# Moving the weight split into the scan steps, and reordering work around the first norms

### What is the reference?

```python
def rmsnorm(x, w):
    y = x * lax.rsqrt(jnp.mean(x * x, axis=-1, keepdims=True) + EPS)
    return y * w

def gla_chunk_scan(q, k, v, logg, s0):          # chunks of 64 tokens, both directions
    def step(s, inp):
        qc, kc, vc, gc = inp
        b = jnp.cumsum(gc, axis=-2)
        b_last = b[..., -1:, :]
        qb, kb = qc * jnp.exp(b), kc * jnp.exp(-b)
        a = jnp.where(mask, qb @ kb.T, 0.0)
        o = qb @ s + a @ vc
        kd = kc * jnp.exp(b_last - b)
        return jnp.exp(b_last) * s + kd.T @ vc, o
    ...
# GLA output: rms_norm(o, g_head) per head, times silu(r), then @ w_out
mod = silu(c) @ w_mod[i] + b_mod[i]             # shift, scale and gate of each layer's norms
```

### What does the change do?

In the GLA scan the split of the next block moves from the end of a head into its steps: ScalarE copies both halves after the first decays of a head, VectorE subtracts one half in step 3 and one in step 4. The scaling of the normed outputs moves from VectorE to ScalarE, and the head's norm weight (now a column) joins VectorE's gating. At the start, eight matmuls of zeros run before the sums and 18 small ones after them, VectorE squares half of x, the first block is split in two halves that take turns with the normed x, and TensorE starts on the first half. In the first norm of layer 0, the conditioning rows are copied before x is rewritten. The last conditioning sums of the first block's layer come one `xbc` block later.

```diff
@@ TensorE
-        pe.wait_ge(*R.next("lo_ready"))
+        if halves:
+            pe.wait_ge(R.sems["low_half"], 1)
+        else:
+            pe.wait_ge(*R.next("lo_ready"))
...
+                    if halves and c == 0 and k == kc // 2:
+                        pe.wait_ge(*R.next("lo_ready"))
...
-                if mod_last(*mod):
+                if mod_last(*mod) and what != "xbc":
                     mod_sums(plain_blocks(mod[0]) + mod[1], mod[0], bank[5])
+            if (what, number) == ("xbc", 6):
+                mod_sums(MODU - 1, 0, bank[5])
...
+    pe.wait_ge(R.sems["dve_step"], 3)
+    zeros = b.cond[:].rearrange("p k s -> p (k s)")
+    for _ in range(8):
+        mm(bank[7][:, 0:S], zeros[:, 0:P], zeros[:, 0:S], start=True, stop=True)
     pe.wait_ge(R.sems["first_loaded"], 32)
-    for c in range(KC):
+    for c in range(KC // 2):
         pe.wait_ge(*R.next("square_ready"))
-        mm(bank[4][:, 0:S], ones, b.part[c % 4][:, 0:S], start=(c == 0), stop=(c == KC - 1)) \
-            .then_inc(*R.made("first_summed" if c < KC - 1 else "sum_ready"))
+        mm(bank[4][:, 0:S], ones, b.part[c][:, 0:S], start=(c == 0), stop=False)
+        pe.wait_ge(R.sems["own_square"], c + 1)
+        last = mm(bank[4][:, 0:S], ones, half_of(b.sg, c), start=False, stop=(c == KC // 2 - 1))
+    last.then_inc(*R.made("sum_ready"))
     g["norms"] += 1
-    stage(6, b.xn1, S, fresh=True)
+    for _ in range(18):
+        mm(bank[7][:, 0:P], ones, ones, start=True, stop=True)
+    unit(b.xn1, S, fresh=True, halves=True)
+    mods(0, 1, bank[5], mod_first(0, 0))
+    stage(5, b.xn1, S)
@@ ScalarE
-    for c in range(KC):
-        if c >= 4:
-            act.wait_ge(*R.next("first_summed"))
-        fn(b.part[c % 4][:, 0:S], b.x[:, c, 0:S], ACT.Square).then_inc(*R.made("square_ready"))
-    R.next("first_summed", 3)
-    rstd_of(S, D)
-    split()
+    for c in range(KC // 2):
+        fn(b.part[c][:, 0:S], b.x[:, c, 0:S], ACT.Square).then_inc(*R.made("square_ready"))
+    rstd_of(S, D)
+    split_half(0)
     for c in range(KC):
+        if c == 2:
+            split_half(1)
         part(b.xn1[0][:, c, :], width=S)
...
             fn(b.small[:, 32 + at:34 + at], b.small[:, 16 + at:18 + at], ACT.Exp, scale=-0.5) \
-                .then_inc(*R.made("osq_ready"))
+                .then_inc(*R.made("act_step"))
+            act.wait_ge(*R.own("act_step"))
+            for tt in range(2):
+                last = fn(b.go[:, 2 * half + tt, :], bank[6 + half][:, tt * DV:(tt + 1) * DV], ACT.Identity,
+                          scale=b.small[:, 32 + at + tt:33 + at + tt])
+            last.then_inc(*R.made("o_taken"))
...
                 decays(h + 1, 0)
+                split_half(0)
+                split_half(1)
                 turned(h + 1, 0)
...
                 output_gate(h + 1, 1)
-                split()
                 g["taken"] += 1
@@ VectorE
     def norm1(name, dst=None):
...
-            if name == "norm1" and c == 4:
-                split()
+            if name == "norm1" and c in (2, 4):
+                split_half(c // 4, "low_half")
...
     dve.wait_ge(R.sems["x_loaded"], 16)
+    for c in range(KC // 2):
+        chunk_of_x = b.x[:, KC // 2 + c, 0:S]
+        ttn(half_of(b.sg, c), chunk_of_x, chunk_of_x, ALU.mult).then_inc(*R.made("own_square"))
...
         second_half(KC - 1)
+        if ahead:
+            take_rows(bank[5])
+            take_mods(i + 1, which * GAPM, GAPM, bank[5])
         if i == 0 and which == 0:
             dve.wait_ge(R.sems["final_inverse"], 1)
             for c in range(KC):
                 stt(b.x[:, c, 0:S], b.x[:, c, 0:S], vec("final", c), b.sg[0][:, 0:S], ALU.mult, ALU.mult) \
                     .then_inc(*R.made("norm_input"))
             dve.wait_ge(*R.own("norm_input"))
-        if ahead:
-            take_rows(bank[5])
-            take_mods(i + 1, which * GAPM, GAPM, bank[5])
...
-        def scale_output(h, half):
-            dve.wait_ge(*R.next("osq_ready"))
-            for tt in (2 * half, 2 * half + 1):
-                col = 32 + 4 * h + tt
-                last = stt(b.go[:, tt, :], bank[6 + half][:, (tt % 2) * DV:(tt % 2 + 1) * DV],
-                           b.small[:, col:col + 1], b.vec[:, gh:gh + DV], ALU.mult, ALU.mult)
-            last.then_inc(*R.made("o_taken"))
...
-            ttn(r, turn_bank[:, o:o + n], r, ALU.mult).then_inc(*R.made("ot_taken"))
+            stt(r, turn_bank[:, o:o + n], vec("g_head", gi * DV // P + c), r, ALU.mult, ALU.mult) \
+                .then_inc(*R.made("ot_taken"))
...
                 if s == 0:
                     if ahead:
                         log_gate(h + 1, 0)
-                    if h:
-                        scale_output(h - 1, 0)
...
                     take_gate(h, 1)
+                    split_half(0)
                 elif s == 4:
                     if ahead:
                         log_gate(h + 1, 1)
-                    if not last_layer:
-                        scale_output(h, 1)
+                    split_half(1)
...
                 elif ahead:
                     take_gate(h + 1, 0)
                     take_weights(h + 1, 1)
-                    split()
                     g["taken"] += 1
-                else:
-                    split()
-        scale_output(GH - 1, 0)
```

More of the change, by code:

```diff
@@ L83 @@
     ("pw2_b", KC), ("g_q", 1), ("g_k", 1), ("c", 2 * KC), ("dt_b", SSM_HEADS), ("a_log", SSM_HEADS),
-    ("g_head", 2 * DV)])
+    ("g_head", 2 * DV // P)])
 CST, NCST = layout([("ident", P), ("ones", P), ("tri", P), ("blocks", P), ("causal", GCH), ("anticausal", GCH),
@@ L176 @@
     "rope_loaded", "keys_swapped", "result_ready", "stored",
-    "cond_ready", "mod_ready", "mod_taken", "mod_rows", "mod_rows_taken", "vmod_loaded0", "vmod_loaded1", "mod_multiplied", "group_summed", "group_rows", "group_ready", "half_ready", "stream_ready", "stream_hi", "hi_ready", "lo_ready", "chunk_ready", "chunk_taken", "part_ready", "part_hi", "part_lo",
+    "cond_ready", "mod_ready", "mod_taken", "mod_rows", "mod_rows_taken", "vmod_loaded0", "vmod_loaded1", "mod_multiplied", "group_summed", "group_rows", "group_ready", "half_ready", "own_square", "low_half", "stream_ready", "stream_hi", "hi_ready", "lo_ready", "chunk_ready", "chunk_taken", "part_ready", "part_hi", "part_lo",
     "dve_step", "act_step", "norm_input", "square_ready", "square_summed", "sum_ready", "stat_read", "rstd_ready",
@@ L185 @@
     "zg_ready", "z_ready", "zlog_ready", "cum_ready", "expb_ready", "gaps_ready", "kd_exp", "kd_ready",
-    "kdt_ready", "kdt_taken", "att_ready", "att_taken", "s_ready", "s_taken", "o_ready", "o_taken", "osq_ready",
+    "kdt_ready", "kdt_taken", "att_ready", "att_taken", "s_ready", "s_taken", "o_ready", "o_taken",
     "ot_ready", "ot_taken", "tapw_ready", "strips_ready", "strips_taken", "strips_joined",
@@ L471, in square_of, with half_of @@
     return b.part[(0, 1, 3)[c % 3]][:]
+def half_of(pair, n):
+    return pair[n // 2][:, (n % 2) * S:(n % 2 + 1) * S]
 def gates_of(b, n):
@@ L625, in unit @@
     def unit(x, t, kc=KC, k0=0, tokens_out=False, fresh=False, single=False,
-             between=None):
+             between=None, halves=False):
         s = g["unit"] % SPL
-        pe.wait_ge(*R.next("lo_ready"))
+        if halves:
+            pe.wait_ge(R.sems["low_half"], 1)
+        else:
+            pe.wait_ge(*R.next("lo_ready"))
         for c in range(1 if single else 2):
@@ L1381, in split_half @@
             act.wait_ge(R.sems[f"raw_loaded{pos % RAW}"], 16 * (pos // RAW + 1))
-            act.wait_ge(*R.next("chunk_ready", 2, "hl_free"))
+            if u >= SPL:
+                act.wait_ge(*R.next("chunk_ready", 2, "hl_free"))
         nc.scalar.copy(b.whi[u % SPL][:, rows, :], b.raw[pos % RAW][:, rows, :]) \
@@ L1965, in parts @@
             part(pair[0][:, c, 0:t], pair[1][:, c, 0:t], width=t)
-    R.next("square_ready", KC)
+    R.next("square_ready", KC // 2)
     parts(KC, b.xn1, S)
@@ L2077, in split, with split_half @@
         g["unit"] += 1
-    def split_half(half):
+    def split_half(half, told=None):
         u = g["unit"]
@@ L2087, in split_half @@
             ins.then_inc(*R.made("lo_ready"))
+        elif told:
+            ins.then_inc(*R.made(told))
         g["unit"] += half
@@ L2119, in stage @@
                     take_rows(bank[5])
-                if mod_last(*beside):
+                if mod_last(*beside) and what != "xbc":
                     m = mod_first(*beside)
                     take_mods(beside[0], m, beside[1] + 1 - m, bank[5])
+            if (what, number) == ("xbc", 6):
+                take_mods(0, mod_first(0, MODU - 1), MODU - mod_first(0, MODU - 1), bank[5])
     def take_rows(bank_of_rows):
@@ L2630, in update @@
                     .then_inc(*R.made("s_taken"))
-        gh = VEC["g_head"][0] + gi * DV
-        def scale_output(h, half):
-            dve.wait_ge(*R.next("osq_ready"))
-            for tt in (2 * half, 2 * half + 1):
```

(6 more changed lines are left out.)

### What did one profiled run look like?

How to read it: one execution, slowest core, us unless ns; L and a number is a source line. 1 busy time by engine, 2 the same in 40 slices (tenths; PEclk the granted TensorE clock), 3 DMA queues, 4 the chain that set the end, 5 groups by cost and what they waited for, 6 DMA issues and landing times.

```text
span 2974.3 us, 43418 instructions
## 1 busy us (share of the span) xinstructions
PE 2867.1 (96%) x18418; PEld 2334.6 (78%) x18418; DVE 1851.9 (62%) x2684; ACT 1135.1 (38%) x1617; POOL 320.1 (11%) x290
## 2 busy tenths in 40 slices
PE   8999999998999999999999999999999999998999
PEld 6888888997955788877657887877778878774899
DVE  4476776556455567664875767557656765546554
ACT  3245575444244322233244222334442223334443
POOL 1000003011001211112002111100111012000110
PEclk9999999999999999999999999999999999988999
DMA  7937324554201244532113454330134443211353
GB/s 291 331 136 254 128 86 170 183 179 178 98 31 43 114 169 159 190 132 106 66 40 145 156 184 170 115 124 30 40 131 183 171 156 127 101 61 41 141 185 128
DMA packets 59618, 407.02 MB, mean 137 GB/s; under 512 B 6520, under 2 KB 9848, under 8 KB 11168
## 3 DMA queue, kind: packets, MB, share of 16 engines
q1 hardware_dynamic: 58224, 400.00, 36.7%
q0 software_dynamic: 1200, 4.23, 0.5%
HBM read 402.60 MB, written 1.09 MB: 136 GB/s over the span
## 4 chain that ended last, share of the span: by engine, by line
PE 85%; DVE 9%; ACT 4%; issue 2%; POOL 1%; DMA 0%; DVEq 0%; ACTq 0%; POOLq 0%
PE bank L621 25%; PE bank L623 24%; PE bank L622 24%; DVE wlo L2075 2%; DVE xnlo L2534 1%; DVE part L2543 1%; ACT whi L1372 1%; PE bank L1116 1%; PE bank L722 1%; PE bank L1166 1%; PE bank L1110 1%; PE bank L1278 1%; PE bank L1260 1%; PE bank L1244 1%; PE bank L1120 1%
## 5 line engine op out<-in xcount | busy, mean ns | idle before, releaser
L2075 DVE TENSOR_TENSOR wlo<-raw,whi 128x2048 fp32r<-128x2048 f32 (+1 forms) x269 | 612.0, 2275 | 429.4 <-ACT whi L1372 429.3
L1372 ACT CAST whi<-raw 128x2048 fp32r<-128x2048 f32 (+1 forms) x269 | 504.9, 1877 | 637.6 <-PE bank L623 632.2
L621 PE MATMUL bank<-xnhi,whi 128*128 128x512 f32 (+2 forms) x1760 | 659.9, 375 | 27.5 <-DVE wlo L2075 10.8
L623 PE MATMUL bank<-xnhi,wlo 128*128 128x512 f32 (+2 forms) x1760 | 647.9, 368 | 0.0
L622 PE MATMUL bank<-xnlo,whi 128*128 128x512 f32 (+2 forms) x1760 | 646.5, 367 | 0.0
L621 PEld LDWEIGHTS bank<-xnhi,whi 128*128 128x128 f32 (+1 forms) x1760 | 333.3, 189 | 126.6 <-issue 49.1
L623 PEld LDWEIGHTS bank<-xnhi,wlo 128*128 128x128 f32 (+1 forms) x1760 | 333.9, 190 | 57.2 <-issue 0.7
L622 PEld LDWEIGHTS bank<-xnlo,whi 128*128 128x128 f32 (+1 forms) x1760 | 334.0, 190 | 54.1 <-issue 0.7
L621 PE MATMUL bank<-hidhi,whi 128*128 128x512 f32 (+1 forms) x1024 | 373.5, 365 | 0.0
L623 PE MATMUL bank<-hidhi,wlo 128*128 128x512 f32 (+1 forms) x1024 | 372.3, 364 | 0.0
L622 PE MATMUL bank<-hidlo,whi 128*128 128x512 f32 (+1 forms) x1024 | 371.3, 363 | 0.0
(11 more groups left out here) (347 smaller groups left out, 4096.6 us busy)
## 6 DMA issues: line engine op xcount, KB each, us to landing
raw<-in_wall SPq DMA_DIRECT2D x317, 1024.0 KB, 4.8
vraw<-in_wall SPq DMA_DIRECT2D x60, 1024.0 KB, 4.8
x<-in_x SPq DMA_DIRECT2D x2, 1024.0 KB, 6.7
bias<-relative_offsets POOLq DMA_DIRECT2D x2, 768.0 KB, 7.4
x<-relative_offsets POOLq DMA_DIRECT2D x2, 768.0 KB, 9.9
out<-x SPq DMA_DIRECT2D x1, 1024.0 KB, 4.8
vec<-in_vec SPq DMA_DIRECT2D x1, 665.0 KB, 9.9
aqk<-aqk POOLq DMA_DIRECT2D x2, 256.0 KB, 3.4
```

The source lines that it names most:

```text
L621: mm(out, wh, xh, start=first, stop=False)
L623: return mm(out, wl, xh, start=False, stop=last)
L1372: nc.scalar.copy(b.whi[u % SPL][:, rows, cols], b.raw[pos % RAW][:, rows, cols]).then_inc(*R.made("hi_ready"))
L2075: ttn(b.wlo[u % SPL][:, rows, cols], b.raw[blocks[u] % RAW][:, rows, cols], b.whi[u % SPL][:, rows, cols], ALU.subtract).then_inc(*R.made( ...
```

### How long did it take before?

| what | value |
|---|---|
| time, median of three | 2972.62 us |
| profiled execution: time / span | 2976.07 us / 2974.3 us |
| TensorE (PE) busy | 2867.1 us, 96% |
| VectorE (DVE) / ScalarE (ACT) / GpSimd (POOL) busy | 1851.9 / 1135.1 / 320.1 us |
| mean granted clock of TensorE | 0.985 |
| scan of layer 0, middle of head 0 (831.9 to 862.6 us) | clock 1.00, PE busy throughout |
| scan of layer 3, 2637 to 2760 us | PE busy 107.8 of 123 us, clock 0.74 to 0.93 |
| all waits of TensorE for VectorE's `wlo` | 18.0 us in 16 |
| all waits of TensorE for VectorE's `modrow` | 13.0 us in 8 |

### What was predicted before the run?

TensorE, busy 96% of the span, was taken to bound the kernel, so only ending its waits or raising its clock counts; 16 + 9 + 3.2 + 2.4 = 30.6 us, less 3, gave 27.6, so 2945 us, range 2932 to 2957.

### Faster or slower?

The kernel now needs 0.97% less time.

The changed kernel takes 2943.67 us (median of five, 2943.66 to 2945.69) where the kernel before took 2972.45 us beside it: ratio 0.9903, 95% interval 0.9891 to 0.9914, so 28.8 us less (26 to 32 by the interval). The profiled execution of after took 2943.67 us, its span is 2941.8 us. That of before lay 3.6 us over its median, so the two traces differ by more than the medians do: 32.5 us of span. Measured a second time, beside 2971.42 us for the kernel before, the same changed kernel took 2948.91 us: ratio 0.9920 (0.9907 to 0.9934), 22.5 us less.

The account below looks back on a forecast made before the run.

Parts of the forecast that it names:

- Scan of layer 0: At three head boundaries TensorE stands 2.5 us and loses 2.8 us to slow clock for the split; 16 us in all.
- Scan of layer 3: At three head boundaries 4.2 us stand on the chain, but VectorE's gates lie close behind; about 9 us gained.
- Less 3 us for new waits between the steps: In the scans, the split's halves and ScalarE's scaling now stand between the steps; 3 us taken off the gain.
- Order of the first norm: First norm of layer 0: TensorE stands 6.19 us for rows copied after writing x; new order returns 3.25 us.
- Start: Kernel start: two engines squaring and a warmed clock may save 1.5 us, half a copy ahead of GpSimd another 0.9.
- Late conditioning sums: Last conditioning sums of the first block's layer, moved one `xbc` block later: counted as nothing.

### Why was the prediction right, and where it was not?

The forecast was 2945 us, 27.6 us less than before; 2943.67 us were measured, 28.8 less, and in a second measurement 22.5 less. That the total came so close is in part luck, because errors cancelled: it rested on 16 + 9 + 3.2 + 2.4 us less 3 for new waits, and the traces, which lie 32.5 us apart, show 12.8 + 5.1 (new waits already taken off) + 3.7 + 2.2, and 6.9 us in a place that had been counted as nothing; 1.8 us lie elsewhere.

The main cause of the gain is that TensorE no longer waits at places where its next work hangs on a split, or a copy, that ScalarE and VectorE had queued last; and such a wait had cost twice, as standing and as a slow clock behind it. In the profiled executions TensorE's busy time fell by 9.3 us (2867.1 to 2857.8) although 10.2 us of useless matmuls had been added at the start (6.01 + 4.18); so the same work took some 19 us less, at a mean granted clock of 0.992 of full speed instead of 0.985, and the other 13 us are standing. Step by step:

- **Scan of layer 0: 16 us expected, 12.8 in the traces.** At each of three heads' ends ScalarE's copy (1.90 us) and VectorE's subtraction (2.30 us) of a weight block stood on the chain of waits; at the first TensorE stood 2.5 us and then worked 6.7 us at a clock of 0.58. The mechanism held. The split moved into the steps alone, with the scaling left on VectorE, took that scan from 122.9 to 111.8 us, and TensorE's clock there was 1.00. With the block's arrival left as it was and only the clock held by useless matmuls it fell to 116.7 us: the clock makes about half. What was oversized is the slow clock: the forecast took three times the first boundary's 2.8 us, but behind the second head the clock was 0.74 over 6.45 us, a loss of only 1.7. The Trainium skill tells the same on the page "TensorE: Matmul & The Clock Gate", section "HAM oscillation — how this bites in real kernels": waits between bursts let the clock fall, the next burst starts at half rate, and the price is half of the slow time. The trace agrees: behind the wait the block's matmuls started 0.43 us apart, and elsewhere 0.23 us.
- **Scan of layer 3: 9 us expected, 5.1 in the traces.** The reason given for less than in layer 0, that VectorE's chain of gates lies close behind, is what the waits show: the split's waits went (2.9 us to none), those for VectorE's state grew from 9.0 to 11.1 us, and TensorE stands 17.9 us, hardly less than before (18.3). What was won is the clock, 0.84 to 0.89. How much of it belongs to the change is not settled: in three traces with the old scan it took 125.0, 125.3 and 121.2 us, in four with the split in the steps 119.8 to 121.3. The two useless matmuls that layer 3 already had at the start of its heads are not what holds it: without them it took 122.7 us at a clock of 0.83, beside 121.3 at 0.87.
- **Less 3 us for new waits between the steps: about 4.4 in the traces.** In layer 0 TensorE's waits in the whole scan are 2.3 us, of which 2.0 were not there before (1.1 of them for the scaling on ScalarE); in layer 3 those for VectorE's state and for the scaling grew by 2.4 us. They are already in the 12.8 and 5.1, so this term was sized too low: without them the two scans would have won about 14.8 and 7.5 us. The scaling's move is worth 1.7 us in layer 0 (111.8 to 110.1 us).
- **Order of the first norm: 3.25 us expected, 3.7 in the traces.** The wait for the conditioning rows fell from 6.19 to 2.91 us, the 3.25 us of writing x less; the rest came from a less slow stretch behind it (a clock of 0.59 over 5.20 us before, 0.65 over 4.83 us after).
- **Start: 2.4 us expected, 2.2 in the traces, on another way.** Two engines squaring and a clock raised ahead of time brought the sums 2.43 us forward, not 1.5 (no run parts the two), and GpSimd's first part starts 3.3 us earlier. But VectorE, with half subtractions of 1.2 and 1.7 us between the parts of x, then sets the pace, so the first block ends only 2.2 us earlier. Behind the useless matmuls TensorE began the block at full speed (granted clock 0.99 from 15.1 to 20.0 us), but it stood about 1 us twice for GpSimd's parts, and from 20.0 to 23.4 us the clock was 0.51.
- **Late conditioning sums: counted as nothing, 6.9 us in the traces. This is the step that failed.** They were taken to be free, but beside `xbc` block 5 TensorE had stood 3.64 us for VectorE's copy of the rows, which came behind 3.5 us of convolution and gating work in VectorE's queue, and its mean clock was 0.67 from 286.0 to 296.5 us. The view of waits listed 13.0 us in 8 waits for those copies; only the longest, 6.19 us, was priced. With the sums alone put back into the changed kernel the wait was 3.64 us again, and its trace fell 6.8 us behind at this place. Its median, 22.1 us under the kernel before, cannot show that, since the whole change won 22.5 to 28.8 us.

With the scan part alone undone a gain of 12.2 us was left, and the moved split alone brought 13.6: together 25.8 us, as much as the whole within its two measurements, so the parts do not visibly hinder one another.

### What carries over to other kernels?

When a profile lists several waits of the busiest engine for one producer, price each of them and not the longest alone, and add what its clock loses in the stretch behind: here a wait of 2.5 to 3.6 us cost four to seven. That second part is not sure, as the same wait lowered the clock in some executions and not in others; compare several traces before you take it for a gain. Look for work that an engine queues last in a loop but that the next turn needs first, and put it where that engine is idle. Where the busiest engine's standing is the same before and after, as in layer 3, the chain behind it has taken over, and only a look at who ends the waits shows that.

### What did the runs show of the hardware?

At the end of a head, a wait of 2.5 us behind 1.3 us of work in 3.8 us was followed by TensorE's granted clock falling to half (1.2 of 2.4 GHz) for some microseconds; a wait of 0.8 us at the same place, behind 1.9 us of useless matmuls, was not. The same wait need not do it each time: near 450 us TensorE waits 2.6 us for a split in all eight profiled executions of these kernels, and in the 20 us around it the mean clock was 0.91 in four of them and 1.00 in the other four. So the slow stretches differ from one execution to the next, and the times with them: two executions of the changed kernel had spans of 2941.8 and 2947.7 us, and the longer one had a clock of 0.91 from 440 to 460 us and of 0.89 from 1480 to 1495 us, where the shorter one had 1.00. Layer 3's unchanged scan took 121 to 125 us, at clocks of 0.88 to 0.84. The kernel before took 2970 to 2980 us on one chip; how much of that is the clock is not shown, as its mean clocks there (0.986 to 0.988) do not order these times.

Behind matmuls of zeros the sums at the start ran faster: eight of zeros took 6.01 us and the sums behind them 0.43 us each, where the eight sums took 6.32 us before, 0.79 us each. The granted clock reads 1.00 for both stretches of sums, so at the very start of a trace the durations tell more than that column.
